# Differential attention on one core: the second short unit of each head stands behind five long units instead of directly behind the first

## The edit

The ten units of a head are taken in the order 0, 2, 3, 4, 5, 6, 1, 7, 8, 9, that is S L L L L L S L L L. A sixth field of a unit keeps its old number, and the row sum and the output are stored under it. The loops, the waits, the buffers (taken by position, k modulo 2) and the rule `swapped_at` stay as they are. `swapped_at` now holds at positions 6, 10, 16, 20, 26, 30 and 36; before, at 10, 11, 20, 21, 30 and 31.

```diff
-    units = [(h,) + u for h in range(HEADS) for u in units]
+    ORDER = (0,) + tuple(range(2, 2 + NU // 2)) + (1,) + tuple(range(2 + NU // 2, NU))
+    units = [(h,) + units[i] + (i,) for h in range(HEADS) for i in ORDER]
...
-        row_sum = lambda k, x: st[k % 2][:, 1, 1:2] if x else g.z0[:, units[k][0], k % NU:k % NU + 1]
+        row_sum = lambda k, x: st[k % 2][:, 1, 1:2] if x else g.z0[:, units[k][0], units[k][5]:units[k][5] + 1]
...
                 def score(k):
-                    h, q0, a, ln, v0 = units[k]
+                    h, q0, a, ln, v0, _i = units[k]
...
                 def times_v(k):
-                    h, q0, a, ln, v0 = units[k]
+                    h, q0, a, ln, v0, _i = units[k]
...
                 def out_of(k):
                     act.wait_ge(outs, k + 1)
-                    nc.scalar.copy(g.o_rows[:, units[k][0], k % NU, :], pO[:, 0:P]).then_inc(ocopied, 1)
+                    nc.scalar.copy(g.o_rows[:, units[k][0], units[k][5], :], pO[:, 0:P]).then_inc(ocopied, 1)
```

## The computation

```python
def diff_attention(q, k, v, p, lambda_init):
    # q, k: (B, T, 4 heads, 2 parts, 64); v: (B, T, 4 heads, 128)
    ...
    def attend(qb):                      # 128 queries
        s = jnp.einsum('bqhcd,bkhcd->bhcqk', qb, k)
        pr = jax.nn.softmax(s, axis=-1)
        amap = pr[:, :, 0] - lam * pr[:, :, 1]
        return jnp.einsum('bhqk,bkhe->bqhe', amap, v)
    ...
    o = rms_norm(o, p['subln_g']) * (1.0 - lambda_init)
```

## Baseline

| what | us |
|---|---|
| median of 3 runs | 2112.89 |
| lowest, highest of them | 2110.06, 2124.27 |
| the profiled execution, its time | 2112.6 |
| its span | 2110.8 |
| of it the attention block | 644.0 to 883.2 |
| TensorE busy (matmul) over the span | 1958.1 |
| VectorE, ScalarE, GpSimd busy | 1389.5, 975.3, 355.1 |

### Its profile

How to read it: one execution, slowest core, us unless ns; L and a number is a source line. 1 busy time by engine, 2 the same in 40 slices (tenths; PEclk the granted TensorE clock), 3 DMA queues, 4 the chain that set the end, 5 groups by cost and what they waited for, 6 DMA issues and landing times. The chain is left out here.

```text
span 2110.8 us, 40868 instructions
## 1 busy us (share of the span) xinstructions
PE 1958.1 (93%) x16327; PEld 1656.2 (78%) x16327; DVE 1389.5 (66%) x2230; ACT 975.3 (46%) x1854; POOL 355.1 (17%) x354
## 2 busy tenths in 40 slices
PE   6999999999667888879999898999999999999999
PEld 4666777777665666668886688999999999988887
DVE  4877757675676678777778557755555556647566
ACT  7454458785574555534454323322322322343433
POOL 0000000000007999374563000000000000000000
PEclk9999999999888999869999999999999999999999
DMA  4111147786950000148983532222222222394343
GB/s 186 60 55 46 69 169 244 256 277 223 361 195 37 1 1 1 34 125 193 203 179 105 181 129 101 90 84 102 87 84 84 84 100 94 135 339 145 100 144 112
DMA packets 151867, 275.22 MB, mean 130 GB/s; under 512 B 12960, under 2 KB 85408, under 8 KB 149504
## 3 DMA queue, kind: packets, MB, share of 16 engines
q1 hardware_dynamic: 151392, 271.27, 39.9%
q10 hardware_dynamic: 288, 1.34, 0.2%
HBM read 169.67 MB, written 99.93 MB: 128 GB/s over the span
## 5 line engine op out<-in xcount | busy, mean ns | idle before, releaser
L222 PE MATMUL normed_acc<-right_t_high,normed_lefts 128*128 128x320 f32 x528 | 163.8, 310 | 3.8 <-DVE normed_lefts L3112 3.8
L223 PE MATMUL normed_acc<-right_t_low,normed_lefts 128*128 128x320 f32 x528 | 163.8, 310 | 0.0
L224 PE MATMUL normed_acc<-right_t_high,normed_lefts 128*128 128x320 f32 x528 | 163.8, 310 | 0.0
L3112 DVE TENSOR_TENSOR normed_lefts<-held_room,normed_lefts 128x512 fp32r<-128x512 f32 x149 | 102.3, 687 | 91.2 <-ACT normed_lefts L2998 91.2
L222 PE MATMUL normed_acc<-normed_nl 128*128 128x512 f32 x385 | 149.8, 389 | 0.0
L224 PE MATMUL normed_acc<-normed_nl,normed_nh 128*128 128x512 f32 x385 | 149.8, 389 | 0.0
L2998 ACT CAST normed_lefts<-held_room 128x512 fp32r<-128x512 f32 x149 | 90.5, 621 | 109.0 <-DVE held_room L3104 38.5
L3020 ACT COPY normed_n<-normed_acc 128x640 f32<-128x640 f32 x64 | 44.5, 696 | 206.8 <-PE normed_acc L224 203.9
L3184 DVE TENSOR_TENSOR normed_nl<-held_room,normed_nh 128x640 fp32r<-128x640 f32 x77 | 63.4, 824 | 91.6 <-ACT normed_nh L3046 91.4
L3046 ACT CAST normed_nh<-held_room 128x640 fp32r<-128x640 f32 x77 | 56.2, 730 | 144.3 <-PE normed_acc L224 127.7
L222 PE MATMUL pj_acc<-parts_nh,pj_w0rest 128*128 128x512 f32 (+1 forms) x288 | 110.4, 383 | 7.1 <-DVE parts_nl L804 7.1
(11 more groups left out here) (414 smaller groups left out, 5648.9 us busy)
## 6 DMA issues: line engine op xcount, KB each, us to landing
held_room<-dram_h SPq DMA_DIRECT2D x77, 320.0 KB, 3.0
dram_sx<-pr_sx SPq DMA_DIRECT2D x16, 1024.0 KB, 4.5
ch_ops<-dram_sx SPq DMA_DIRECT2D x56, 256.0 KB, 5.2
dram_h<-held_room SPq DMA_DIRECT2D x44, 320.0 KB, 2.3
pj_packed<-in_w_in SPq DMA_DIRECT2D x24, 512.0 KB, 5.0
heads_vt<-dram_ab SPq DMA_DIRECT2D x44, 256.0 KB, 8.0
held_room<-in_w_gate SPq DMA_DIRECT2D x22, 512.0 KB, 4.3
held_room<-in_w_up SPq DMA_DIRECT2D x22, 512.0 KB, 4.3
```

The lines of the kernel that those rows point to most:

```text
L222: nc.tensor.matmul(out, ll, rh, start=start, stop=False, skip_group_check=onto_kept)
L223: nc.tensor.matmul(out, lh, rl, start=False, stop=False, skip_group_check=onto_kept)
L224: return nc.tensor.matmul(out, lh, rh, start=False, stop=stop, skip_group_check=onto_kept)
L3112: tt(lefts[:, q % LEFTS, 1, :], raw[:, y, QUARTER[p], :], lefts[:, q % LEFTS, 0, :].bitcast(F32), ALU.subtract).then_inc(low, 1)
```

## Measured

Run time stayed within half a per cent, up by 0.31%.

The changed kernel is slower by 0.31%: ratio 1.0031, 95% interval 1.0021 to 1.0042, that is 6.6 us (4.4 to 8.9). Its median is 2123.69 us over 20 runs, with 2115.36 for 20 runs of the kernel before. The forecast was + 3.3 us on a median of 2112.89 from three runs, 2116 us with a range of 2110 to 2123, and "within 1%". On that base the measured ratio gives 2119.4 us, inside the range. The median of 2123.69 itself lies 0.7 us above the range's upper end: the kernel before turned out 2.5 us slower over 20 runs than over those three. The two medians differ by 8.3 us and the means by 7.2; the text goes by the ratio. The direction was right, and the size was twice the forecast, whose 3.3 us lie outside the interval of 4.4 to 8.9.

What follows compares the result with a forecast made beforehand. The attention was taken as bound by a serial 5.90 us chain in long units and by TensorE's work in short ones. 5.6 − 2.3 + 0 = + 3.3 us on 2112.9 gave about 2116 us, range 2110 to 2123.

Steps and rivals of the forecast that it cites:

- What bounds a long and a short unit: Attention: long units bound by a serial chain of 5.90 us, short ones by TensorE's leftover work plus a 0.68 copy wait.
- Second short unit of heads 1 to 3: Moved behind two long units, it goes from 3.88 to 5.25 us: 1.37 more, three times, 4.1 us.
- Head 0: Its second short unit moves from the cold start to seventh place, 3.75 to 5.25 us: 1.5 us more.
- Long units behind a short one: The first two: TensorE's 4.9 and 4.25 us of work stay under the chain's 5.90, so no cost.
- The cold start: Head 0's first long units come 3.75 us earlier, with a cold array; left unchanged, bounds + 1.05 and − 0.86.
- The falls behind pairs: Clock falls in heads 1 and 3 behind two short units both vanish: − 2.3 us, bounds 0 and + 7.6.
- VectorE against GpSimd: Weighted differences slowed beside GpSimd in the attention: no change taken, bounds − 1.6 and + 2 us.
- Rival B: Attention: the clock gains nothing, falls stay or move to 1.65 us idle stretches; 2118.5 to 2122 us, chance 0.28.
- C: Comes out even: no 0.68 copy wait at the new place, falls go, fewer collisions; − 1.0, 2112 us, chance 0.15.
- D: Clearly slower: array goes cold behind every short unit, 1.91 us more per half-clock long unit; up to 2145 us, chance 0.03.
- Everything behind the barrier the same: Stages behind the all-engine barrier ending the attention keep their time; a change over a microsecond or two would refute.
- The total: Whole kernel: 5.6 − 2.3 + 0 = + 3.3 us, 2112.9 to about 2116 us.

Runs made afterwards that it cites:

- e7: Kernel before (old order) with GpSimd's inverse operations cut to one element each, the inverse left out; ratio 0.9998 to the kernel before.
- e8: Changed kernel (new order) with GpSimd's inverse operations cut to one element each, the inverse left out; ratio 1.0014 to the kernel before.
- e9: Against the kernel before: one short unit first, all 32 long ones, then seven short; VectorE's inverse transposes moved to positions 16 to 31; ratio 0.9926.
- e2: Kernel before with the new order in head 0 only, heads 1 to 3 in the old order; ratio 1.0010 to the kernel before.
- e1: Changed kernel with head 0 back in the old order, heads 1 to 3 in the new one; ratio 1.0004 to the kernel before.
- e3: Changed kernel with the moved short units taken out of `swapped_at` (TensorE's usual order, ScalarE's copy ahead of the exponentials); ratio 1.0053 to the kernel before.
- e4: Kernel before with the second short unit at each head's end (S L L L L L L L L S); ratio 0.9987 to the kernel before.
- e5: Changed kernel with 9 unread matmuls of 256 columns in TensorE's idle time of head 0's first four units; ratio 1.0015 to the kernel before.
- e6: Kernel before plus unread matmuls: 7 at the stage's start, 5 and 3 in the two long units behind each pair in heads 1 to 3; ratio 0.9988.

## Looking back

### Why the prediction was right or wrong, point by point

- *What bounds a long and a short unit.* Right. It is the chain of 5.90 us for long units, and TensorE's list with the one wait for short ones: e7 and e8 show 5.90 in row upon row once GpSimd is quiet, e9 shows the short unit at 5.17, 3.88 and 2.5 by what is ahead of it.
- *Second short unit of heads 1 to 3, 3.88 to 5.25.* Right: 5.25, 5.16 and 5.16, where 3 × 1.37 = 4.1 was forecast and 3.9 measured. (The first short units of these heads, forecast unchanged, took 0.3 us less in sum.)
- *Head 0, 3.75 to 5.25.* 5.52 in the changed kernel (a difference of 2.40 us beside GpSimd held up the maximum), 5.17 in e2: + 1.8 and + 1.4 for a forecast of 1.5. In the changed kernel this unit also waited 1.04 us for the copy instead of 0.68.
- *Long units behind a short one are hidden.* Right, 5.93 and 5.90. Idle time was 1.14 and 1.65, forecast 1.0 and 1.65.
- *The cold start, "I leave these as they are".* This is the mis-sized term. It was forecast at 0 with bounds from − 0.9 to + 1.05 and measured + 2.7 (5.5 against 2.8). Over all profiles, the three unfilled starts with a pair (before, e1, e7) have 2.8, 3.5 and 1.9, mean 2.7; the six with one short unit (after, e2, e3, e4, e8, e9) have 5.5, 3.6, 3.7, 3.8, 5.5 and 5.7, mean 4.7. So + 1.9 is the likely size. The step that failed is leaving the long units at the start as they are, as if the array warmed in the same time in either order. With nothing turned or multiplied behind the first long unit's scores, TensorE stood idle for 2.96 us instead of 1.64, and a third long unit was at or near half clock in three of the six profiles (after, e8, e9), while the bound of + 1.05 was taken from two units only. e5 shows that idle time is what makes the start slow; that the 1.3 us more of it makes the difference between the orders is inferred from the two traces.
- *The falls behind pairs vanish, − 2.3.* Right in this profile, and by luck near the mean: 3.5 us per kernel with three pairs and 1.0 for the new order (after, e5, e8) give − 2.5. With e3 (6.3 us) the new order's mean is 2.4 and the term − 1.1. The reason given (only the pair's pattern brings them) was too strong: e1, e2, e5 and e8 have one fall each, and e3 has four, all in the third long unit behind a lone short one, whose scores follow 1.4 to 1.65 us of idle time.
- *VectorE against GpSimd, no change.* Right: − 0.1 in the account, and e7 against e8 rules it out.
- *Rival B* (clock gains nothing, 2118.5 to 2122) holds the measured size within its + 5.6 to + 9. In the profile of the changed kernel its mechanism was not there behind the start: what was missing was the cold start. In e1, e2, e3, e5 and e8 falls did move to idle stretches of 1.4 to 1.65 us, as it says, though less often than behind pairs. *C* is out: a wait of 0.68 or more is there in every moved unit, and where e3 takes it away another one takes its place. *D* did not happen: no two long units at half clock behind a short one.
- *Everything behind the barrier the same.* The profile shows + 2.1 us there, and + 1.6 in the tail. The 2.1 are no more than the spread: over the twelve profiles the same instructions of the next block took 49.5 to 53.7 us, the rest 1175.7 to 1182.9, and the part ahead of the attention 639.3 to 646.1. The tail is open. With a long unit last and the new order ahead of it (after, e1, e3, e5, e8) it had the fall in all five profiles, 16.8 to 16.9 us; with the old order ahead (before, e2, e6, e7) in two of four, 16.7 and 15.25. In the new order the scores of the last two units follow 1.14 and 1.65 us of idle TensorE, in the old order 0.30 each. So some of the tail's + 1.6 may be the change's, + 0.9 by these means; no experiment tests it.
- *The total.* With the terms as the profiles give them in the mean, 3.9 + 1.4 + 1.9 − 2.5 = + 4.7 us, inside the measured 4.4 to 8.9; with e3 counted among the falls it is + 6.1. About 2 us of the middle value of 6.6 are not accounted for in the first sum and 0.5 in the second. The tail would add up to 0.9 to either.

### What to carry to other kernels

In a software pipeline over units of two sizes, price a unit by what the units ahead of it leave to the busiest engine: small units next to each other share that bill, and each one moved between large ones pays it alone; all of them at the end, where they also shorten the drain, were worth 0.74% here. A start from a cold array is a term of its own: count TensorE's idle time over all units until the clock has risen, in the new order, and fill it if nothing useful is at hand (here it made the stage 4.3 and 2.8 us shorter, a gain that the program's time does not show by itself). A difference of a few microseconds between two profiles of a program this long must be cut at common instructions first, since stretches with the same code differed by up to 7 us.

### What the runs showed of the hardware

- At the start of the stage the same three long units took 23.2 us with TensorE idle between the chain's steps and 18.2 us with 9 unread matmuls in the gaps: work added to an idle TensorE made the stage shorter by 4.3 us.
- With the same instructions and nearly the same idle times the clock fell in one head and not in the next: behind 9 of 12 pairs, and behind 8 of 35 short units that stand alone. A term like this has a chance and a size, 0.9 to 2.2 us here, and a single profile gives neither.
